# Norm factors through DRAM instead of a broadcast matmul, and a different load order, in a two-branch attention layer

**Trace summary.** The page is one execution under the profiler, slowest core; times in us unless marked ns, Lnnn a source line. Parts: engine busy times, 40 slices in busy tenths (PEclk is TensorE's granted clock), DMA queues, the critical chain, the costliest instruction groups (busy, mean ns, idle before and its releaser), DMA issues.

```text
span 393.8 us, 8162 instructions; the slowest of 8 cores (390.0 to 393.8 us)
## 1 busy us (share of the span) xinstructions
PE 367.6 (93%) x3101; PEld 284.3 (72%) x3101; DVE 260.2 (66%) x658; ACT 210.7 (54%) x447; POOL 88.5 (22%) x101
## 2 busy tenths in 40 slices
PE   1599799999999999999999899999999999899994
PEld 1478588556886468874588778888898888786651
DVE  2866866338463635453327477998899898677775
ACT  3575662725553453523335365676687668374623
POOL 3388300400431130402020014412222212100000
PEclk9999899999999999999999999999999999999998
DMA  7998976251246131110130545876755538857002
GB/s 178 309 331 270 251 252 218 55 213 55 105 163 226 43 109 54 55 55 0 37 45 13 151 123 209 240 205 192 215 153 176 178 92 263 277 188 284 7 0 107
DMA packets 18063, 59.99 MB, mean 152 GB/s; under 512 B 1994, under 2 KB 3434, under 8 KB 18026
## 3 DMA queue, kind: packets, MB, share of 16 engines
q1 hardware_dynamic: 18026, 59.48, 48.2%
HBM read 58.19 MB, written 1.28 MB: 151 GB/s over the span
## 4 chain that ended last, share of the span: by engine, by line
PE 70%; DMA 10%; DVE 9%; ACT 5%; issue 3%; SPq 2%; POOL 1%; DVEq 0%
PE bank L1523 33%; PE bank L1516 19%; DMA w_stage<-w_p 8%; PE bank L1496 5%; PE bank L1661 4%; PE bank L1598 3%; PE bank L1646 3%; DMA x_stage<-x_tiles 3%; DVE w_ring L1240 2%; DVE scores_odd L1359 1%; DVE probs_t L1395 1%; PE bank L1623 1%; ACT w_ring L1061 1%; PE bank L1482 1%; PE bank L1625 1%
## 5 line engine op out<-in xcount | busy, mean ns | idle before, releaser
L1523 PE MATMUL bank<-h_own,w_ring 128*128 128x256 f16 (+1 forms) x792 | 93.0, 274 | 1.6 <-issue 1.6
L1523 PEld LDWEIGHTS bank<-h_own,w_ring 128*128 128x128 f16 x792 | 76.3, 98 | 12.5 <-issue 1.7
L1516 PE MATMUL bank<-wv,h_chunks 128*128 128x260 f16 x672 | 78.3, 277 | 0.2 <-DVE h_chunks L1303 0.2
L1516 PEld LDWEIGHTS bank<-wv,h_chunks 128*128 128x128 f16 x672 | 66.4, 99 | 11.0 <-issue 0.4
L1523 PE MATMUL bank<-h_chunks,wk 128*128 128x512 f16 (+1 forms) x384 | 74.1, 352 | 0.0
L1523 PEld LDWEIGHTS bank<-h_chunks,wk 128*128 128x128 f16 x384 | 37.5, 98 | 33.9
L1240 DVE SCALAR_TENSOR_TENSOR w_ring<-w_stage,w_ring 128x1024 f16<-128x1024 f32 x42 | 51.7, 1231 | 7.4 <-ACT w_ring L1061 6.1
L1182 DVE SCALAR_TENSOR_TENSOR keys<-bank,bias,keys 64x512 f16<-64x512 f32 (+1 forms) x40 | 25.7, 643 | 45.4 <-ACT keys L988 44.9
L988 ACT ACTIVATE keys<-bank,bias 64x512 f16<-64x512 f32 (+1 forms) x40 | 23.8, 596 | 46.2 <-PE bank L1523 45.9
L918 POOL TENSOR_SCALAR w_ring<-w_stage 128x1024 f16<-128x1024 f32 x19 | 20.8, 1095 | 87.3 <-PE bank L1523 82.5
L1124 ACT ACTIVATE probs_t<-bank 128x512 f16<-128x512 f32 x40 | 23.6, 589 | 24.9 <-PE bank L1646 24.9
(11 more groups left out here) (174 smaller groups left out, 558.9 us busy)
## 6 DMA issues: line engine op xcount, KB each, us to landing
w_stage<-w_p SPq DMA_DIRECT2D x44, 512.0 KB, 4.7
x_stage<-x_tiles SPq DMA_DIRECT2D x16, 512.0 KB, 6.0
c_row<-forget_c SPq DMA_DIRECT2D x8, 576.0 KB, 4.5
x_rows_early<-x_natural SPq DMA_DIRECT2D x8, 512.0 KB, 7.0
w_out_stage<-w_p SPq DMA_DIRECT2D x8, 512.0 KB, 5.9
x_rows<-x_natural SPq DMA_DIRECT2D x7, 512.0 KB, 8.0
c_row<-forget_c SPq DMA_DIRECT2D x8, 448.0 KB, 4.5
w_stage_early<-w_v SPq DMA_DIRECT2D x2, 520.0 KB, 9.0
```

The source lines that it names most:

```text
L1516: ins = pe.matmul(dst[:, 0:2 * VP], h_of(c, a)[:, k, t * P:(t + 1) * P], wv16[:, b, k, 2 * g * VP:2 * (g + 1) * VP], **flags)
L1523: ins = pe.matmul(dst[:, 0:n_cols], w[a][:, k, :], h_of(c, b)[:, k, 0:n_cols], **flags)
```

**Timings so far.**

| what | value |
|---|---|
| time, median of 3 | 393.81 us (lowest 392.99) |
| the profiled execution | 395.53 us, its span 393.8 us |
| TensorE busy | 367.6 us, 93% of the span |
| VectorE, ScalarE, GpSimd busy | 260.2, 210.7, 88.5 us |
| granted TensorE clock, slowest core | 0.992 |
| 16 DMA engines | 59.99 MB, mean 152 GB/s |
| value projection, line 1516 | 672 matmuls of 277 ns, 78.3 us |
| key and other projections, line 1523 | 792 of 274 ns and 384 of 352 ns |
| chain that ended last | TensorE 70%, DMA 10%, VectorE 9%, ScalarE 5% |

**Task.**

```python
def hybrid_layer(x, w_in, b_in, sinks, rel_bias, w_br_a, w_br_b, w_out, g_pre, g_post):
    h = rms_norm(x, g_pre)                 # x * rsqrt(mean(x^2) + 1e-6) * g_pre, x is 2048 x 1024
    z = jnp.einsum('bsd,dp->bsp', h, w_in) + b_in
    qa, ka, va, ga, qf, kf, vf, gf, fz, ma, mb = split_columns(z)
    ya = swa_sink_attention(qa, ka, va, sinks, rel_bias) * silu(ga)     # window of 128
    yb = forgetting_attention(qf, kf, vf, log_sigmoid(fz)) * silu(gf)   # causal, 8 heads of 64
    merged = sigmoid(ma) * (ya @ w_br_a) + sigmoid(mb) * (yb @ w_br_b)
    return x + rms_norm(merged @ w_out, g_post)
```

**Modification.** From the fifth piece on (`FIRST = 4`) VectorE makes only the reciprocal; the sync queue stores the factors to DRAM (`factor_rows`) and loads them back to all partitions in the place of the diagonal, and the multiplications read them there. The `ss` job and the diagonal are left out for these six pieces. The norm comes one job later than before, `hilo` at the same one. The constants have a transfer of their own instead of riding with the first tile. The third piece and the panels 6 and 7 are loaded ahead of the walk through the plan, and the fourth piece after the second square step of the third. The first jobs on the own tiles are cut in passes by weight part and panel. The ring has a fourth place (`w_spare`, on memory of the row buffers, free after the last square), panels take the place that came free first, and splits come earlier. In the last output tile the left half is finished before the right one, and VectorE's last steps are interleaved by half.

```diff
         def stages(p):
-            return [("sq", p), ("root", p), ("ss", p), None, ("hilo", p)]
+            if p < FIRST:
+                return [("sq", p), ("root", p), ("ss", p), None, ("hilo", p)]
+            return [("sq", p), ("root", p), ("row", p), ("norm", p), ("hilo", p)]
...
-                split_ahead()
+                if p[0] != "ka":
+                    split_ahead()
...
-                if c == 1 and i in (0, 4):
+                if c == 1 and i in (1, 4):
                     split_ahead()
...
         add(("band",))
+        split_ahead()
         own_jobs(2 + FILL_FIRST)
...
+        for p in self.ring:
+            if RING not in taken and self.steps.index(("split", p)) > last_square:
+                taken[RING] = None
+            r = min(taken, key=lambda q: -1 if taken[q] is None else taken[q])
+            self.place_of[p], self.freed_by[p] = r, taken[r]
+            taken[r] = self.job_no[("va", 2) if p[0] == "va" else p]
...
+    r_dram = nc.dram_tensor("factor_rows", [len(PIECES), PW], F32, kind="Internal").ap()
...
             load_x(0)
+            sp.dma_start(data[:, :], data_c).then_inc(consts_loaded, 16)
             load_w(0)
...
             load_rows(EARLY_X + 1)
+            load_x(2)
+            load_w(6)
+            load_w(7)
...
+                    elif st[0] == "root" and st[1] >= FIRST:
+                        p = st[1]
+                        n = tiles_before(p)
+                        sp.wait_ge(inverted, p - FIRST + 1)
+                        sp.dma_start(r_dram[p, 0:piece_width(p)].rearrange("(q i) -> q i", q=P),
+                                     rms[:, 1, n:n + len(PIECES[p])]).then_inc(factors_stored, 16)
+                    elif st[0] == "row":
+                        p = st[1]
+                        sp.wait_ge(factors_stored, 16 * (p - FIRST + 1))
+                        sp.wait_ge(normed_h, KT * p)
...
+                        sp.dma_start(diag[:, 0:piece_width(p)],
+                                     r_dram[p:p + 1, 0:piece_width(p)].to_broadcast([P, piece_width(p)])
+                                     ).then_inc(factors_loaded, 16)
-                    elif st[0] == "hilo" and st[1] + 2 < len(PIECES):
+                    elif st[0] == "hilo" and 4 <= st[1] + 2 < len(PIECES):
                         load_x(st[1] + 2)
                     elif st[0] == "sq":
                         load_rows(tiles_before(st[1]) + st[2] + 2)
+                        if st == ("sq", 2, 1):
+                            load_x(3)
...
+                    if p >= FIRST:
+                        dve.reciprocal(rms[:, 1, tiles], rms[:, 1, tiles]).then_inc(inverted, 1)
+                        continue
...
+                    else:
+                        dve.wait_ge(factors_loaded, 16 * (p - FIRST + 1))
+                        inverse = diag[:, 0:w].rearrange("p (n i) -> p i n", n=P)
```

More of the change, by code:

```diff
@@ L81 @@
 VARIED = ((9,), (10, 11), (12, 13, 14, 15))
-FIRST_JOBS = [("v", 0, 0), ("v", 1, 0), ("v", 0, 1), ("v", 1, 1)] + [("k", 0, j) for j in range(4)]
+PASSES = {("v", 0, 0): [(0, 0, 0), (0, 0, 1), (1, 0, None), (0, 1, 0), (0, 1, 1)],
[3 rows of a table added]
+PASSES.update({("k", 0, j): [(0, 0, None), (1, 0, None), (0, 1, None)] for j in range(4)})
 def varied_of(slot):
@@ L116 @@
 ND = D_SINK + H
+assert ND <= 2 * P
 Q_PEN, Q_NSEL, Q_SEL = 0, 2 * NSEG, 4 * NSEG
@@ L213, in job_and_stage @@
                 square(stage[1])
-            elif stage and stage[0] != "ss":
+            elif stage and stage[0] not in ("ss", "norm"):
                 add(stage)
             add(("evac", j))
+            if stage and stage[0] == "norm":
+                add(stage)
             if stage and stage[0] == "ss":
@@ L226, in __init__ @@
         add(("root", 0))
-        split(("v", 1))
         add(("norm", 0))
@@ L230, in __init__ @@
         add(("hilo", 0))
-        add(("high", ("v", 0, 0)))
-        add(("low_h", ("v", 0, 0)))
+        split(("v", 1))
+        for _ in range(3):
+            add(("pass", ("v", 0, 0)))
         add(("columns", 1))
@@ L240, in __init__ @@
         split(("v", 3))
-        add(("high", ("v", 0, 1)))
-        add(("low_h", ("v", 0, 1)))
+        for _ in range(3):
+            add(("pass", ("v", 0, 1)))
         add(("norm", 1))
@@ L387, in __init__, with build @@
         self.mg = [j for j in self.jobs if j[0] == "mg"]
-        self.ring_job = {}
-        for p, r in self.ring.items():
-            self.ring_job[r] = self.job_no[("va", 2) if p[0] == "va" else p]
+        last_square = max(i for i, st in enumerate(self.steps) if st[0] == "sq")
+        self.place_of, self.freed_by, taken = {}, {}, {r: None for r in range(RING)}
+        for p in self.ring:
[4 more added lines that the diff above has]
+            taken[r] = self.job_no[("va", 2) if p[0] == "va" else p]
+        self.tiles_squared = sum(st[0] == "sq" for st in self.steps)
 PLAN = Schedule()
-def build(nc, x_first, x_tiles, x_natural, x_own, w_v, w_p, shape_c, rel_c, offsets, g_post, out):
+def build(nc, x_tiles, x_natural, x_own, w_v, w_p, data_c, shape_c, rel_c, offsets, g_post, out):
     plan = PLAN
+    r_dram = nc.dram_tensor("factor_rows", [len(PIECES), PW], F32, kind="Internal").ap()
     e_dram = nc.dram_tensor("band_rows", [H * BROWS], F32, kind="Internal").ap()
@@ L414, in place @@
         return nc.alloc_sbuf_tensor_at(name, shape, dt, offset=start)
-    data = place("data", [P, ND], F32)
+    data = place("data", [P, 2 * P], F32)
     shp = place("shapes", [P, NQ], F32)
@@ L457, in build @@
     hch_end = top[0]
+    spare_at = top[0]
     x_rows = [place("x_rows_early", [P, D], F32, [v_at + 14 * H * 2 * DH * 2]), place("x_rows", [P, D], F32)]
+    w_spare = place("w_spare", [P, 2, KT, P], F16, [spare_at])
     at = [hch_at[1]]
@@ L531, in build @@
         bank = [ctx.enter_context(nc.psum_tensor(f"bank{i}", [P, 4 * P], F32)) for i in range(8)]
-        xf = xs[:, 0, :, :, :].rearrange("p i k n -> p (i k n)")[:, 0:KT * P + ND]
         pj, sc, tp, acc_bank = bank[0:2], bank[2:4], bank[4:6], bank[6:8]
@@ L552, in build @@
         half_loaded = sem("half_loaded")
+        consts_loaded = sem("consts_loaded")
         columns_squared = sem("columns_squared")
@@ L557, in build @@
         diag_made = sem("diag_made")
+        inverted = sem("inverted")
+        factors_stored = sem("factors_stored")
+        factors_loaded = sem("factors_loaded")
         normed_h = sem("normed_h")
@@ L703, in w_parts, with wait_place @@
                 return [w_out16[:, panel[1], part, :].rearrange("p (k n) -> p k n", n=P) for part in range(2)]
-            return [w_ring[:, plan.ring[panel] % RING, part, :, :] for part in range(2)]
+            if plan.place_of[panel] == RING:
+                return [w_spare[:, part, :, :] for part in range(2)]
+            return [w_ring[:, plan.place_of[panel], part, :, :] for part in range(2)]
+        def wait_place(eng, panel):
+            if panel in plan.ring and plan.freed_by[panel] is not None:
+                eng.wait_ge(projected, plan.freed_by[panel] + 1)
+            elif panel in plan.ring and plan.place_of[panel] == RING:
+                eng.wait_ge(squared, plan.tiles_squared)
         def panel_of(job):
@@ L748, in load_x @@
                 elif p == 0:
-                    sp.dma_start(xf[:, 0:KT * P // 2], x_first[:, 0:KT * P // 2]).then_inc(half_loaded, 16)
-                    sp.dma_start(xf[:, KT * P // 2:], x_first[:, KT * P // 2:]).then_inc(x_loaded[0], 16)
+                    for half, loaded in ((0, half_loaded), (1, x_loaded[0])):
+                        sp.dma_start(xs[:, 0, 0, k_half(half), :], x_tiles[0][:, k_half(half), :]).then_inc(loaded, 16)
                     return
-                if p == 2:
-                    sp.wait_ge(prepared, 4)
                 for i, t in enumerate(PIECES[p]):
@@ L808, in _ @@
                         load_w_out(st[1][1] + WST_OUT)
-                    elif st[0] == "split" and plan.stage_no[st[1]] + WST >= EARLY:
+                    elif st[0] == "split" and plan.stage_no[st[1]] + WST >= 8:
                         load_w(plan.stage_no[st[1]] + WST)
-                    elif st[0] == "hilo" and st[1] + 2 < len(PIECES):
+                    elif st[0] == "root" and st[1] >= FIRST:
[8 more added lines that the diff above has]
+                        sp.wait_ge(normed_h, KT * p)
+                        if p == FIRST:
+                            sp.wait_ge(projected, plan.job_no["ss", FIRST - 1] + 1)
+                        sp.dma_start(diag[:, 0:piece_width(p)],
+                                     r_dram[p:p + 1, 0:piece_width(p)].to_broadcast([P, piece_width(p)])
+                                     ).then_inc(factors_loaded, 16)
+                    elif st[0] == "hilo" and 4 <= st[1] + 2 < len(PIECES):
                         load_x(st[1] + 2)
@@ L864, in _ @@
                                ).then_inc(prepared, 1)
+            pool.wait_ge(consts_loaded, 16)
```

(103 more changed lines are left out.)

**Estimate beforehand.** The prediction took TensorE, busy 367.6 of 393.8 us, to bound the kernel. Gains of 4.0 + 1.3 + 0.5 + 0.5 + 0.4 = 6.7 us gave 387.1 us; it predicted 387.3 us, range 384.0 to 391.5.

**Effect.** The edit cost 11.5% of the run time.

The changed kernel takes 439.62 us (median; 438.11 to 443.67) against 393.81 us. The ratio, 1.1145 with a 95% interval of 1.1083 to 1.1207, is that of the fast executions alone, 438.79 and 438.11 against 393.81 and 392.99 us; two slow ones of the kernel before took 420.24 and 420.02 us.

A forecast was written before the change was run, and what follows sets the result against it.

The forecast's parts named there:

- that is under 6.1 us together ... I expect the round trip to stay hidden: From the fifth piece on: factor store and load through DRAM take under 6.1 us and do not hold up TensorE.
- the 6.6 us that the prediction counted as hidden: Cover for the DRAM round trip: about one value job, 24 matmuls of 277 ns, with the norm one job later.
- the rival of an in-order engine that stands, at 405 us: Sync queue stands on norm and factor store, loads go late; six TensorE waits of some 3 us; slower by over 2%: 0.05.
- The 2.7 us from load order, passes, ring and tail: Gains: 1.3 us load order, 0.5 first transfer and passes, 0.5 ring and splits in attention, 0.4 last gain products.
- the wait of 1.88 us before a diagonal matmul: TensorE's wait at 44.87 us behind a late panel's conversion and the squares; the new load order gets 1.3 us back.
- The 4.0 us of the six matmul jobs: Six broadcast jobs leave TensorE from the fifth piece on: 4.0 us gained, between projections standing back to back.

**Why the prediction was wrong.**

The prediction was 387.3 us, from a sum of 6.7 us gained that gives 387.1; the kernel takes 439.6 us, a side to which it gave a chance of 0.05. The main cause is the way of the norm factors through DRAM, and in it the store: 1 KB in 128 packets of 8 bytes took 12.9 us to land, and VectorE stood still for the factors for 58.9 us in six norms. With only the matmul route put back, and everything else left changed, the kernel took 396.0 us, 1.002 times the time before. With 512 bytes a packet instead of 8, it took 402.0 us. More than half of the growth came by the clock that the route's stops, and a lower level after them, cost TensorE. The profiled executions, in us, with TensorE's waits summed:

| kernel | time | TensorE busy | TensorE waits |
|---|---|---|---|
| before | 395.5 | 367.6 | 20.3 |
| changed | 438.8 | 393.1 | 37.9 |
| changed, matmul route put back | 394.8 | 366.7 | 20.4 |
| changed, x loads issued behind the factors | 416.7 | 370.5 | 38.6 |
| changed, 512 bytes from each partition | 402.0 | 370.4 | 23.4 |
| before, TensorE held still twice for 10 us | 420.9 | 374.6 | 38.4 |

- **Step that failed: "that is under 6.1 us together ... I expect the round trip to stay hidden".** This was the time of a store to DRAM and a broadcast load back. It was bounded by two rows of the kernel before, 1.6 us for a store of 64 KB and 4.5 us for a load of 448 KB. But that store has 512 bytes in each partition and this one 8; the count of bytes was the wrong measure. The store took 12.9 us and the load 5.5. The round trip was 18.4 us in the piece before the first hole (store issued at 88.02, multiplications begun at 106.44), not 6.1, against the 6.6 us that the prediction counted as hidden. The Trainium skill (DMA: Bandwidth & Descriptors, Specifications) puts 512 B as the least transfer for line rate and says that below it the DMA engine does read-modify-write. The trace agrees that less is slower, 64 KB in packets of 512 bytes in 1.5 us and 0.5 KB in packets of 4 bytes in 14.5 us; no run here shows the read-modify-write.
- **The queue ahead was left out of the sum as well.** Four of the six stores stand behind 2 to 2.5 MB of x tiles, rows and weights in the same queue, and took 12.0 to 14.4 us; the fifth stands behind 1.5 MB and took 8.2 us. With the x loads moved behind, these five took 3.4 to 10.3 us. With 512-byte packets behind the loads the first four took 6.7 to 7.3 us, and the last, with nothing ahead, 1.5 us. Loads ahead and small packets each cost a store several microseconds, and they do not simply add. Moving the loads did not shorten TensorE's waits (38.6 us against 37.9), and the load back then took 8.0 us instead of 5.5.
- **Where it reached TensorE.** The prediction named the rival of an in-order engine that stands, at 405 us, but on the sync queue, with late x and weight loads. It was VectorE's and ScalarE's order: the norm waits for the factors, the conversion of `h_chunks` waits for the norm, and the bank evacuations stand behind both. TensorE stopped twice, for 9.1 and 9.6 us, for a free bank. The other four late norms cost TensorE no stop: in the first piece the round trip was 17.7 us (57.95 to 75.62) and stayed hidden, so the cover was longer there than the 6.6 us counted. Waits rose by 17.6 us (20.3 to 37.9). That this is near the rival's 18 us, six pieces of 3 us, is luck.
- **Nothing was said of the clock.** TensorE was busy 25.5 us longer with twelve matmul halves (4.5 us) less, so slower matmuls cost 30.0 us. The granted clock fell to 0.50 at each stop; in the kernel before with two stops of 10.0 us put in, that cost 3.5 us a stop, and the kernel took 420.9 us for 20.0 us of waiting. By this measure some 23 us are left (an estimate: 30.0 less 7.0) for what came after. The clock came back to 1.00 after the first stop, fell to 0.81 at 120 us and held that, but for the second stop, until 283 us. That is neither of the two levels of 1.2 and 2.4 GHz, and what set it is open. It came in the profiled execution on all eight cores, and each of the five executions had at least four cores with a mean clock near 0.91. With the matmul route put back no core in ten executions had a mean under 0.981. But the kernel with stops alone and the one with the x loads moved had as much waiting without it, in one execution each. And the route is not needed for a clock like it: in one execution of the kernel before, four cores had a mean clock of 0.82 and took 455 to 457 us, and the other four 391 to 393 us at 0.99. So whether the route brings the 0.81 about or only meets it often is open as well. The Trainium skill (TensorE: Matmul & The Clock Gate, Part 1: The HAM clock gate) tells of a peak-current limit that takes a whole die to 13/16, 0.81, of the clock once three of its cores run dense matmuls, and holds it there while the load lasts. The trace agrees in the number and in that the cores of a die fell together; it differs for the kernel before, where eight cores ran at 0.992 to 0.998 in the profiled execution with TensorE 93% busy, and there the measurement decides. No run here shows the reason.
- **The 2.7 us from load order, passes, ring and tail did not come.** With the matmul put back these parts together gave 1.0021, interval 0.9996 to 1.0047, so at most 0.2 us in the good direction, and TensorE's waits sum to 20.4 us against 20.3. Of them, the wait of 1.88 us before a diagonal matmul did go, as said; but the first projection began 0.6 us and the first job on the next chunk 1.7 us later, so that this matmul came only 0.3 us earlier.
- **The 4.0 us of the six matmul jobs**, which the prediction took as all on the path, were never seen by themselves; no run has the jobs gone without the DRAM route. The rows of a half, 0.379 us, are the same after.

What stays open: whether the small packets are slow one by one or because 128 of them go into the same 1 KB of DRAM. Spreading the same 8 bytes over separate 512-byte rows was not tried, nor were the larger packets and the moved loads together. And open is what sets the clock of 0.81, some 23 us of the 43.3 us by which the span grew.

**What to carry to other kernels.**

Size a transfer by bytes per packet and by what stands ahead of it in its queue, not by its total: with nothing issued in the microseconds before, 0.5 KB in packets of 4 bytes took 14.5 us, and 64 KB in packets of 512 bytes took 1.5 us at the same place in the order. Before taking a broadcast off TensorE, compare its price (0.67 us a piece here) with the whole latency of the other way, and see which in-order engine will wait and what work stands behind it. A stop of TensorE cost its length and 3.5 us more here, at half clock after it. Before a change of time is put down to shorter waits, split it into TensorE's waits and its busy time: of the 22.9 us that moving the x loads gave, 22.6 us were busy time at a higher clock.

**What the runs showed of the hardware that was not expected.**

- A store of 4 bytes from each of 128 partitions, with nothing issued in the 13 us before it, took 14.5 us (7.8 us on one core, 12.8 to 15.0 us on the other seven), and 15.6 us with the x loads moved behind the factors. A store of 512 bytes from each, at the same place, took 1.5 us on all eight cores.
- A weight panel of 512 KB issued 3 us behind that store of 4-byte packets landed after 15.8 us; the median of the panels was 5.6 us.
- The load back of 128 KB took 3.0 us after stores of 512-byte packets and 5.5 us after stores of 8-byte packets.
- After a stop of 9 us the granted clock was back at 1.00 for some 3 us, then fell to 0.81 without a gap in the matmuls and held that, but for a second stop, until 283 us. After stops of 10 us in the other kernel it was back at 1.00 within 8 us, and no 0.81 followed.
- In one execution of the kernel before, the four cores of one die ran at a mean clock of 0.82, the other four at 0.99: 455 to 457 us against 391 to 393.
